# FFN down projections of a two-layer decoder trunk in two column passes, twelve of 44 units as 2x2 block products with one product fewer

**Profiler page.** The page is one execution under the profiler, slowest core; times in us unless marked ns, Lnnn a source line. Parts: engine busy times, 40 slices in busy tenths (PEclk is TensorE's granted clock), DMA queues, the critical chain, the costliest instruction groups (busy, mean ns, idle before and its releaser), DMA issues. The chain is left out here.

```text
span 2027.9 us, 26273 instructions
## 1 busy us (share of the span) xinstructions
PE 1993.6 (98%) x9991; PEld 1700.5 (84%) x9991; DVE 1440.6 (71%) x1487; ACT 1054.6 (52%) x1190; POOL 89.8 (4%) x113
## 2 busy tenths in 40 slices
PE   7999999999999999999999999999999999999999
PEld 7999988888888887888897888788888888878887
DVE  6868555789988898444466885569888998864443
ACT  5478435555555555343365664455555555543332
POOL 1130200000000000000002320000000000000000
PEclk9999999999999999999999999999999999999999
DMA  7454653555555557555545335355555555575552
GB/s 272 168 190 163 229 190 106 203 193 201 192 201 200 194 206 248 190 201 189 171 145 176 122 124 180 110 187 194 200 202 192 206 189 205 200 253 189 188 200 88
DMA packets 190161, 378.03 MB, mean 186 GB/s; under 512 B 6122, under 2 KB 10484, under 8 KB 189716
## 3 DMA queue, kind: packets, MB, share of 16 engines
q1 hardware_dynamic: 189648, 376.02, 53.9%
q0 software_dynamic: 272, 1.13, 0.2%
q10 hardware_dynamic: 180, 0.05, 0.0%
HBM read 375.08 MB, written 2.10 MB: 186 GB/s over the span
## 5 line engine op out<-in xcount | busy, mean ns | idle before, releaser
L511 ACT ACTIVATE w_hi<-raw 128x2048 fp32r<-128x2048 f32 (+2 forms) x299 | 563.3, 1887 | 513.7 <-PE bank L1524 314.6
L914 DVE TENSOR_TENSOR w_lo<-raw,w_hi 128x2048 fp32r<-128x2048 f32 (+2 forms) x183 | 410.5, 2249 | 321.4 <-ACT w_hi L511 320.9
L1524 PE MATMUL bank<-w_hi,act_hi 128*128 128x512 f32 (+2 forms) x1184 | 455.4, 385 | 5.8 <-DVE act_lo L950 3.8
L1524 PE MATMUL bank<-w_hi,act_lo 128*128 128x512 f32 (+2 forms) x1184 | 451.6, 381 | 0.0
L1524 PE MATMUL bank<-w_lo,act_hi 128*128 128x512 f32 (+2 forms) x1184 | 451.2, 381 | 0.0
L1609 PE MATMUL bank<-w_hi,act_hi 128*128 128x512 f32 x1048 | 410.2, 391 | 3.6 <-DVE act_lo L919 3.6
L1609 PE MATMUL bank<-w_hi,act_lo 128*128 128x512 f32 x1048 | 408.1, 389 | 0.0
L1609 PE MATMUL bank<-raw_lo,act_hi 128*128 128x512 f32 x1048 | 407.7, 389 | 0.0
L914 DVE TENSOR_TENSOR raw_lo<-raw,w_hi 128x2048 fp32r<-128x2048 f32 x116 | 265.6, 2289 | 98.0 <-ACT w_hi L511 95.8
L1524 PEld LDWEIGHTS bank<-w_hi,act_hi 128*128 128x128 f32 x1184 | 222.3, 188 | 48.8 <-DVE act_lo L950 5.0
L1524 PEld LDWEIGHTS bank<-w_hi,act_lo 128*128 128x128 f32 x1184 | 222.3, 188 | 41.6
(11 more groups left out here) (219 smaller groups left out, 2091.3 us busy)
## 6 DMA issues: line engine op xcount, KB each, us to landing
raw<-in_ffn_w_in SPq DMA_DIRECT2D x176, 1024.0 KB, 5.2
raw<-in_ffn_w_out SPq DMA_DIRECT2D x88, 1024.0 KB, 5.0
raw<-in_lru_w_in SPq DMA_DIRECT2D x32, 1024.0 KB, 5.5
raw<-in_lru_w_out SPq DMA_DIRECT2D x16, 1024.0 KB, 5.0
raw<-in_w_o SPq DMA_DIRECT2D x16, 1024.0 KB, 5.1
raw<-in_w_ukv SPq DMA_DIRECT2D x8, 1024.0 KB, 5.3
raw<-in_w_uq SPq DMA_DIRECT2D x8, 768.0 KB, 4.7
raw<-in_w_dkv SPq DMA_DIRECT2D x8, 576.0 KB, 3.7
```

The source lines that it names most:

```text
L511: A.activation(flat_chunk(w_hi, s, size), flat_chunk(raw, s, size), ACT.Copy).then_inc(w_hi_done, 1)
L914: V.tensor_tensor(flat_chunk(to, s, size), flat_chunk(raw, s, size), flat_chunk(w_hi, s, size).bitcast(F32), ALU.subtract).then_inc(w_lo_d ...
L1524: i = T.matmul(outs[t], x_part, wp, start=first and n == 0, stop=last and n == 2)
```

**Timings so far.**

| what | value |
|---|---|
| time, median of three | 2030.3 us |
| the profiled execution: its time, its span | 2029.66 us, 2027.9 us |
| TensorE (PE) busy, share of the span | 1993.6 us, 98% |
| VectorE (DVE) busy | 1440.6 us, 71% |
| ScalarE (ACT) busy | 1054.6 us, 52% |
| granted TensorE clock, all 40 slices | 9 tenths or more |
| HBM | 186 GB/s over the span |
| from 780 to 1060 us (first FFN down projection and what follows): PE's waits | 1.5 us on `act_lo` (L950), 0.6 us on `w_lo` |
| from 1740 us to the end (second one): PE's waits | 1.5 us on `act_lo` (L950) |

**Task.**

```python
D_MODEL, SEQ, DEPTH = 2048, 256, 2
D_FF = ((8 * D_MODEL // 3 + 255) // 256) * 256      # 5632
...
def swiglu(hn, w_in, w_out):
    u = hn @ w_in
    return (jax.nn.silu(u[..., :D_FF]) * u[..., D_FF:]) @ w_out
...
    for layer in range(DEPTH):
        hn = rmsnorm(h, norm_mix[layer])
        if layer < N_A:
            h = h + rglru_block(hn, ...)
        else:
            h = h + mla_block(hn, k_sh, v_sh, ...)
        h = h + swiglu(rmsnorm(h, norm_ffn[layer]), ffn_w_in[layer], ffn_w_out[layer])
        if layer == N_A - 1:
            k_sh, v_sh = shared_kv(h, ...)
```

**Patch.** Both FFN down projections go in two passes, each over half (1024) of the columns and all 44 row tiles of the weights; a pass has 22 units of two row tiles by 1024 columns, 1 MB each. A pass adds its results into four banks, and the other four hold the shared products of the block form; the two sets swap roles in the second pass. Units 2, 5, 8, 11, 14 and 17 of each pass are block products with seven products of three matmuls. For each of them VectorE also makes four sums of activation tiles of 128x128 and ScalarE and VectorE split them. VectorE combines the shared products once per pass and adds them to `h`, and adds the four results at the end of the pass. The last unit of a pass finishes its banks one after the other, and the output's second half is stored in four parts of 128x512. The loops over groups are unrolled. After the first FFN, the transposes of `h` of column blocks 2 and 3 come behind the first two chunks of the `w_dkv` product; before, those of block 3 alone came behind the first. Weights of these stages, and the first four chunks of `w_dkv`, are loaded when the slot's last chunk was used.

```diff
-DOWN_G = (4, FB, 4, FB)
-DOWN_G0 = (0, 4, 4 + FB, 8 + FB)
+DOWN_G = (4, 2 * FB, 4, 2 * FB)
+DOWN_G0 = (0, 4, 4 + 2 * FB, 8 + 2 * FB)
...
-FIRST_ORDER = (2, 0, 1, 3)
 S_BLOCKS = FB - 1
+PASS_UNITS = 2 * FB
+DOWN_UNITS = 2 * PASS_UNITS
+DOWN_SUMS = (2, 5, 8, 11, 14, 17)
+UP_TILES, DOWN_TILES = (0, 1, 2, 3), (0, 2, 1, 3)
+SUM_BLOCKS = S_BLOCKS + 2
+SUMS = len(S_UNITS) * S_BLOCKS + 2 * len(DOWN_SUMS)
...
+            def two_pass(w, c0):
+                by_pass = w.rearrange("(k p) (h n) -> p h k n", p=P, h=2)
+                for n in range(DOWN_UNITS):
+                    half, v = divmod(n, PASS_UNITS)
+                    load((c0 + n) // 4, n % 4, by_pass[:, half, 2 * v:2 * v + 2, :],
+                         raw[n % 4].rearrange("p (k f) n -> p k (f n)", k=2), True)
...
+        def hT_bank(kind, b, q):
+            return ps[((4, 5), (6, 7), (0, 2), (1, 3))[b][q // 2] if kind == 1 else 2 * b + q // 2]
...
+            for b in range(2, NB):
+                for t in range(NT):
+                    sp_.wait_ge(out_ready, 2 * b + t - 3)
+                    sp_.dma_start(out_v[:, t, b * W:(b + 1) * W], h[:, t, b * W:(b + 1) * W]).then_inc(stored, 16)
+            sp_.wait_ge(stored, 16 * (2 + 2 * NT))
...
+            def split_sums(m, s, q, e, tiles=UP_TILES, g_no=None):
+                b21, b12 = tiles[1], tiles[2]
+                first = slice(0, b21 + 1, b21)
+                act.wait_ge(chunk_used, 4 * m + s - 3)
+                if g_no is not None:
+                    act.wait_ge(g_sum, g_no + 1)
+                    j = g_no % 3
+                    A.activation(s_hi[:, j, :, :], s_raw[:, j, :, :], ACT.Copy).then_inc(g_sum_hi, 1)
                 act.wait_ge(raw_in[s], 16 * m + 16)
-                act.wait_ge(chunk_used, 4 * m + s - 3)
-                A.activation(w_hi[s][:, 0:2, :], raw[s][:, 0:2, :], ACT.Copy)
+                A.activation(w_hi[s][:, first, :], raw[s][:, first, :], ACT.Copy)
                 A.activation(w_hi[s][:, 3, :], raw[s][:, 3, :], ACT.Copy)
                 act.wait_ge(t_sum, 3 * q + 1)
-                A.activation(sum_hi_tiles(s)[:, 0:2, :], sum_tiles(t_raw, s)[:, 0:2, :], ACT.Copy).then_inc(sum_hi, 1)
+                A.activation(sum_hi_tiles(e)[:, 0:2, :], sum_tiles(t_raw, e)[:, 0:2, :], ACT.Copy).then_inc(sum_hi, 1)
                 act.wait_ge(t_sum, 3 * q + 2)
-                A.activation(w_hi[s][:, 2, :], raw[s][:, 2, :], ACT.Copy).then_inc(sum_hi, 1)
+                A.activation(w_hi[s][:, b12, :], raw[s][:, b12, :], ACT.Copy).then_inc(sum_hi, 1)
                 act.wait_ge(t_sum, 3 * q + 3)
-                A.activation(sum_hi_tiles(s)[:, 2, :], sum_tiles(t_raw, s)[:, 2, :], ACT.Copy).then_inc(w_hi_done, 1)
+                A.activation(sum_hi_tiles(e)[:, 2, :], sum_tiles(t_raw, e)[:, 2, :], ACT.Copy).then_inc(w_hi_done, 1)
+            def down_split(f, n):
+                if n >= DOWN_UNITS:
+                    split((DOWN_C[2 * f + 1] + n) // 4, n % 4)
...
+            def two_pass(f):
+                d = 2 * f + 1
+                c0 = DOWN_C[d]
+                def p1_out(n, half):
+                    act.wait_ge(chunk_used, c0 + n + 1)
+                    act.wait_ge(h_shared, 2 * f + half)
+                    A.activation(gtmp[:, 0, :], banks_of(half == 0)[1][0][:, :], ACT.Copy).then_inc(p1_done, 1)
+                for n in range(DOWN_UNITS - 4):
+                    half, v = divmod(n, PASS_UNITS)
+                    if n == 0:
+                        gT_out(FB - 1, FB * (f + 1), ps[0:2])
+                        stationary(d, 1, act_slot(1))
+                    if v == DOWN_SUMS[-1]:
+                        p1_out(n, half)
+                    if n % 2:
+                        stationary(d, (n + 3) // 2, act_slot((n + 3) // 2))
+                    if half == 1 and v == 1 and d < 3:
+                        squares(d, 0)
+                        squares(d, 1)
+                    down_split(f, n + 4)
+                if d < 3:
+                    for n in range(4):
+                        if n in (1, 2):
+                            act_tiles(d, n - 1)
+                        if n == 3:
+                            squares(d, 2)
+                            squares(d, 3)
+                            act_tiles(d, 2)
+                        split((c0 + DOWN_UNITS + n) // 4, n)
...
+            def shared_add(shared, n_p1, n_done):
+                n = 2 * n_p1
+                dve.wait_ge(p1_done, n_p1 + 1)
+                V.tensor_tensor(mix[:, 0, :], gtmp[:, 0, :], shared[2][:, :], ALU.add).then_inc(u_step, 1)
+                dve.wait_ge(u_step, n + 1)
+                V.tensor_tensor(gtmp[:, 1, :], mix[:, 0, :], shared[3][:, :], ALU.add).then_inc(u_step, 1)
+                dve.wait_ge(u_step, n + 2)
+                V.tensor_tensor(mix[:, 1, :], gtmp[:, 1, :], shared[1][:, :], ALU.add)
+                V.tensor_tensor(mix[:, 0, :], mix[:, 0, :], shared[1][:, :], ALU.add).then_inc(u_done, 1)
+                dve.wait_ge(u_done, n_done + 1)
+            def down_sums(f, n):
+                d, g_no = 2 * f + 1, down_sum_no(n)
+                v, o, j = n % PASS_UNITS, 2 * len(DOWN_SUMS) * f + g_no, g_no % 3
+                m, s = (DOWN_C[d] + n) // 4, n % 4
+                dve.wait_ge(gT_act, FB * f + v // 2 + 1)
+                dve.wait_ge(chunk_used, 4 * m + s - 3)
+                a11, a21 = feat[:, 2 * v, 0:P], feat[:, 2 * v, P:SEQ]
+                a12, a22 = feat[:, 2 * v + 1, 0:P], feat[:, 2 * v + 1, P:SEQ]
+                V.tensor_tensor(s_raw[:, j, 0, :], a22, a21, ALU.subtract).then_inc(g_sum_step, 1)
+                V.tensor_tensor(s_raw[:, j, 2, :], a11, a21, ALU.subtract)
+                dve.wait_ge(g_sum_step, 2 * o + 1)
+                V.scalar_tensor_tensor(out=s_raw[:, j, 1, :], in0=s_raw[:, j, 0, :], scalar=-1.0, in1=a11,
+                                       op0=ALU.mult, op1=ALU.subtract).then_inc(g_sum_step, 1)
+                dve.wait_ge(g_sum_step, 2 * o + 2)
+                V.tensor_tensor(s_raw[:, j, 3, :], a12, s_raw[:, j, 1, :], ALU.add).then_inc(g_sum, 1)
+                sums(m, s, down_unit_no(f, n), g_no % 2, DOWN_TILES)
+            def down_split(f, n):
+                m, s = (DOWN_C[2 * f + 1] + n) // 4, n % 4
+                if n >= DOWN_UNITS:
+                    split(m, s)
+                elif down_sum(n):
+                    g_no = down_sum_no(n)
+                    o, j = 2 * len(DOWN_SUMS) * f + g_no, g_no % 3
+                    dve.wait_ge(g_sum_hi, o + 1)
+                    V.tensor_tensor(s_lo[:, j, :, :], s_raw[:, j, :, :], s_hi[:, j, :, :].bitcast(F32),
+                                    ALU.subtract).then_inc(g_sum_lo, 1)
+                    split_sums(m, s, down_unit_no(f, n), g_no % 2)
+                else:
+                    split(m, s, to=raw_lo)
+            def two_pass(f):
+                d = 2 * f + 1
+                def shared_to_h(half):
+                    n = 4 * f + 2 * half
+                    shared_add(banks_of(half == 0)[1], SUM_BLOCKS * f + S_BLOCKS + half,
+                               (FB + 2) * f + FB + half)
+                    for t in range(NT):
+                        hb = h[:, t, (2 * half) * W:(2 * half + 1) * W]
+                        V.tensor_tensor(hb, hb, gtmp[:, t, :], ALU.add)
+                    for t in range(NT):
+                        hb = h[:, t, (2 * half + 1) * W:(2 * half + 2) * W]
+                        i = V.tensor_tensor(hb, hb, mix[:, t, :], ALU.subtract)
+                    i.then_inc(h_shared, 1)
+                def results_to_h(half):
+                    result = banks_of(half == 0)[0]
+                    dve.wait_ge(h_shared, 2 * f + half + 1)
+                    for b in (0, 1):
+                        for t in range(NT):
+                            if b + t < 2:
+                                dve.wait_ge(bank_done, 6 * f + 3 * half + 2 * b + t + 1)
+                            else:
+                                dve.wait_ge(chunk_used, DOWN_C[d] + PASS_UNITS * (half + 1))
+                            hb = h[:, t, (2 * half + b) * W:(2 * half + b + 1) * W]
+                            i = V.tensor_tensor(hb, hb, result[2 * t + b][:, :], ALU.add)
+                            if d == 3 and half:
+                                i.then_inc(out_ready, 1)
+                            elif t:
+                                i.then_inc(h_done, 1)
+                for n in range(DOWN_UNITS - 4):
+                    half, v = divmod(n, PASS_UNITS)
+                    if n == 0:
+                        stationary(1, act_slot(1), DOWN_G0[d] + 2)
+                    if v == DOWN_SUMS[-1]:
+                        if half and d < 3:
+                            dve.wait_ge(h_sq, NB * d + 2)
+                        shared_to_h(half)
+                    if n % 2:
+                        stationary((n + 3) // 2, act_slot((n + 3) // 2), DOWN_G0[d] + (n + 3) // 2 + 1)
```

(172 more changed lines are left out.)

122 lines of the change are left out of this document (59 added, 63 removed).

**Estimate beforehand.** The prediction took TensorE to bound the kernel in both FFN down projections. Its sum was 2030.3 - 16.3 (fewer matmuls) + 3 (starts) + 0.5 (handover) - 1 (end) = 2016.5 us, range 2013 to 2023.

**After the run.** The edit hardly moved the run time (-0.29%).

The changed kernel takes 2024.1 us (median of nine executions, 2023.6 to 2027.9) against 2030.9 us for the kernel before in the same comparison; the ratio is 0.9971, 95% interval 0.9961 to 0.9981. That is 6.8 us faster, where 13.8 us were forecast, and the time lies above the range given, 2013 to 2023 us.

A forecast was written before the change was run, and what follows sets the result against it.

The forecast's parts named there:

- The saving: Both FFN down projections: 72 fewer matmuls at 0.227 us, 16.3 us, all on TensorE's path.
- VectorE's load: Down projections, steady state: VectorE 15.0 us per three units against TensorE's 15.6, about 96% loaded; the steady state holds.
- The feared case: Down projections: VectorE becomes the limit, 17 us per three units against 15.6, about 2050 us; chance small, slower 0.03.
- The edges at the start: Start of each down projection: second unit's transposes and first block unit about 1.5 us later, 3 us for both layers.
- the other forecast terms: All but the start edges: 2030.3 us before, 16.3 saved, 0.5 added at the handover, 1 saved at the end.
- The handover to the latent projection: After the first FFN: one more column block comes late, costing 0 to 2 us, entered as 0.5.
- The end: End of the kernel, after TensorE stops: smaller last adds and stores give back about 1 us.

**Why the prediction missed by half.**

**The main cause.** The change makes the kernel only 6.8 us faster because in both layers TensorE stands still for 3.8 us ahead of the third unit of the down projection (unit 2, counted from 0), and then works at half clock for some 3.4 us, which costs 1.6 us more. It waits for the low parts of the second group of stationary tiles, the activations, which VectorE makes by subtracting (the split). Before, a group of four row tiles fed four chunks of 512 columns, so the second group was read first by the fifth chunk; in two passes it feeds two units, and the second group is read by unit 2. Its split kept its old place in the queues of VectorE and ScalarE, behind the weight split of unit 3. Moving it ahead of that one split, with no work taken away, brought the kernel from 2024.1 to 2016.3 us; moving the first two groups further ahead, into VectorE's idle time, brought 2012.2 us.

**The saving.** Forecast: 72 matmuls at 0.227 us, 16.3 us. Right in this kernel too: at full clock the period of three units is 15.64 us, 69 x 0.2267, in every one of the stretches between starts and pass changes.

**VectorE's load.** Forecast: 96% in the steady state, and TensorE never idle. The outcome held, the load is 90% (42.3 of 46.9 us). Records of successive VectorE instructions overlap by some 0.08 us (a sum recorded with 0.69 us is followed after 0.60), so a sum of mean durations is too high when instructions are short. The feared case in which VectorE is the limit didn't come.

**The edges at the start: the step that failed.** Forecast: the weight sums ahead of the last gating delay the first block unit by about 1.5 us in each layer, 3 us in all. Measured: 3.8 + 1.6 = 5.4 us in each layer, 10.8 us in all. The forecast followed the weight splits of unit 2 through VectorE's queue and left out the other operand. In the trace the weight splits end at 806.56 us, only 0.4 us after TensorE could have used them, so the delay that was forecast is there with 0.4 us and is covered by the longer wait; the split of the stationary tiles ends 3.3 us later. The forecast also put the clock at nothing, where the slow stretch behind this wait cost 1.6 us. With 10.8 in place of 3, the other forecast terms give 2024.3; the measured time is 2024.1.

**The handover to the latent projection.** Forecast: 0 to 2 us, taken as 0.5. The trace has one wait of 0.8 us there where it had 0.6.

**The end.** Forecast: about 1 us. TensorE's last matmul ends 4.6 us ahead of the end of the span before and 3.3 us after, so 1.3 us. All terms together: -16.3 + 10.8 + 0.2 - 1.3 = -6.6 us, and 6.8 us less were measured. That it fits so closely is luck. Single executions of either kernel scatter by some 4 us, the spans of the two profiled ones lie only 4.9 us apart (2027.9 and 2023.0), and the trace has a small loss besides: from the start of unit 3 in the second layer (1803.28) to the last matmul (2019.28) are 950 steps, 215.4 us at 0.2267, and they took 216.0. These 0.6 us lie around the ends of the two passes, with no wait listed, and their cause is open.

**The half clock.** The trace shows 3.6 us of standing still, followed by 4 us at 0.57 of full clock on average, with matmuls 0.42 to 0.43 us apart. The Trainium skill, "TensorE: Matmul & The Clock Gate", section "What's actually happening", says that activity releases the throttle and lack of it brings the lower level of 1.2 GHz back; this trace agrees. The same page of the Trainium skill, section "Wait — 56ns, not 53.3ns?", gives 426.7 ns from start to start at 512 columns at the low level, and the trace agrees with 0.42 to 0.43 us; for the high level it gives 215.7 ns, where these matmuls take 226.7 ns, and here the measurement decides. With the wait cut to 1.5 us by the reordering, the clock stayed at 1.00 there in both layers of the trace, and unit 2 took 4.9 us and not 6.5. The other executions agree: the mean granted clock was 0.995 to 0.998 in all nine of the changed kernel, and 0.999 to 1.000 in the three others of the reordered one.

**What to carry to other kernels.**

When a change alters how many units of work a loaded or prepared operand feeds, go through every operand of the first few units and ask at which place in its producer's queue it stands; the one prepared in time for the old order may now be the last to come. Preparation that depends on nothing recent belongs in an idle gap ahead of the stage, not in the stage. And a wait of TensorE that grows to some microseconds should be priced with the slow stretch behind it: here 1.6 us on top of 3.8.

**What the runs showed of the hardware that was not expected.**

The clock falls after shorter waits too, but not each time. Ahead of the attention TensorE waits 2.5 us in every one of these kernels for normalized queries. In the profiled execution of the kernel with the second stationary split moved ahead of unit 3's the clock fell behind it:

```profile
1100.00:1102.00 2.00, 0.00 (x0) 0.00 (x0) 1.93 (x6) 0.42 (x2) 0.00 (x0) 0.95 0.96 297
1102.00:1104.00 2.00, 1.77 (x9) 1.78 (x10) 0.17 (x1) 0.00 (x0) 0.00 (x0) 0.50 0.51 197
1104.00:1106.00 2.00, 2.00 (x11) 2.00 (x11) 0.90 (x3) 0.92 (x2) 0.00 (x0) 0.69 0.00 0
```

In the kernel with the first two groups moved ahead it fell there too. In the trace of the changed kernel the same wait, of the same 2.5 us, is followed by a clock of 1.00:

```profile
1102.00:1104.00 2.00, 0.84 (x4) 0.38 (x2) 1.02 (x2) 0.66 (x2) 0.92 (x1) 1.00 0.56 110
1104.00:1106.00 2.00, 0.64 (x6) 0.65 (x7) 1.25 (x4) 0.00 (x0) 0.00 (x0) 1.00 1.02 396
1106.00:1108.00 2.00, 2.00 (x17) 2.00 (x15) 1.06 (x3) 1.07 (x2) 0.00 (x0) 1.00 0.05 18
```

It stayed at 1.00 there in the kernel before and in the one with unit 2 plain as well, so it fell in two of five traces. The trace of the kernel with the second split moved has two more falls, both at a place where every kernel waits about 1.8 us for split activations at the start of an up projection. The first of these waits, and a window around each fall:

```profile
322.67 0.50 PE L1766 MATMUL bank<-w_hi,act_hi 128*128 128x512 f32 x1 [1.80 <-DVE act_lo L1002]
...
322.00:330.00 8.00, 7.33 (x25) 5.94 (x26) 4.27 (x6) 4.45 (x11) 0.00 (x0) 0.79 0.00 0
...
1308.00:1318.00 10.00, 9.30 (x34) 7.49 (x35) 5.79 (x9) 6.45 (x12) 0.00 (x0) 0.83 0.06 10
```

In the changed kernel both windows have a clock of 1.00; over the five traces, each with two such waits, the clock fell behind three of the ten. The execution with the three falls took 2020.3 us, the other three of that kernel 2015.9 to 2016.4. At the 1.6 us that the lower clock cost in unit 2, the three falls make 4.8 us, an estimate, where the difference is 4.1 us. What decides whether a wait of this length costs the clock was not tried.
